# Layer norms of a decoder trunk: rows centred and scaled on VectorE, weight and bias put on behind the transpose by ScalarE

## The chip, the cores and the metric

One Trainium2 chip, one of its cores. The metric is the device time of the whole kernel in microseconds (us). The kernel before takes 889.16 us (median of 3 runs, 888.66 to 889.86).

## The reference, cut to what matters

Two layers of a decoder over 256 tokens of 1024 features, fp32. Each layer is a mixer (three kinds of attention, gated) and a dense SwiGLU FFN, and each is followed by a layer norm; one more norm stands in front.

```python
def _layer_norm(x, g, b):
    mu = jnp.mean(xf, axis=-1, keepdims=True)
    var = jnp.mean(jnp.square(xf - mu), axis=-1, keepdims=True)
    y = (xf - mu) * lax.rsqrt(var + LN_EPS)
    return (y * g + b).astype(x.dtype)
...
    x = _layer_norm(x, ln_in_g, ln_in_b)
    for l in range(DEPTH):
        mix = _mixer(x, w_in[l], b_f[l], w_pa[l], w_pb[l], w_pc[l], w_o[l])
        x = _layer_norm(DN_ALPHA * x + mix, ln1_g[l], ln1_b[l])
        ffn = _swiglu(x, w_gate[l], w_up[l], w_down[l])
        x = _layer_norm(DN_ALPHA * x + ffn, ln2_g[l], ln2_b[l])
```

The normed x is needed twice: turned (features on partitions) as the operand of the next matmuls, and as it is (tokens on partitions) for the residual sum.

## The kernel before, in words

The 256 tokens are two tiles of 128 (t = 0, 1). fp32 products are made of three matmuls on fp32r parts: hi x hi, lo weight x hi, hi weight x lo (line 1040). So each weight piece (128 partitions x up to 2048 columns, 1 MB) is loaded by SP into one of three `raw` buffers (line 666), cast by ScalarE into `w_hi` (line 760) and subtracted by VectorE into `w_lo` (line 856), in rings of five. SP waits for `lo_done` of the piece three before, ScalarE for the last matmul on the piece five before.

`write_plan` (line 128) writes one list of steps by hand, and every engine walks it in that order and does its own part of each step. A `hi` step is SP's load and ScalarE's cast; a `lo` step is VectorE's subtraction; `mm` puts out what `lo` steps its piece still lacks, one more, and, if a piece was freed, one `hi`. A `turn` step (line 142) is four TensorE transposes into a PSUM bank (line 1055), ScalarE's cast of the bank into `act_hi` (line 764) and VectorE's subtraction into `act_lo` (line 861). A norm is two steps on VectorE: `statistics` (lines 960 to 998: residual sum, bn_stats, three Newton steps for 1/sqrt) and `scale` (line 999: for each half row two passes, line 1003 with the weight vector and line 1006 with the bias vector, from `gain_bias`, which SP fills with both vectors broadcast over the partitions). `gain_bias` shares its memory with the attention's probabilities (`shared`).

The opening (lines 220 to 229): SP loads x0, x1, the identity, weight and bias rows of the first norm, then three pieces, then the tables. VectorE does the statistics of both tiles together, scales tile 0, does `w_lo` of piece 0, the two turns of tile 0, `w_lo` of piece 1, scales tile 1. The first two units of `w_in` (512 columns each) run tile by tile (line 341): both units for tile 0, and tile 1 is turned in between; then both units for tile 1. Behind them come the unit of 134 columns with the forget gate's logits (`forget`, lines 793 and 872; TensorE sums them up at line 1075) and the other units with the attention woven in.

The inner norms lie at seams: behind `w_o` (before the FFN) and behind `w_down` (before the next layer's `w_in`). There `second_norm` (line 203) puts tile 1's scaling and turns between tile 0's first four blocks of 12 matmuls. The last norm, behind layer 1's FFN, goes straight out.

Of the kernel before, what the change touches and what calls it, by code (L numbers as in the profile page):

```python
# [27 lines left out]
P = 128  # L28
# [12 lines left out]
NW = 512  # L41
# [28 lines left out]
def layer_pieces(layer, w):  # L70
# [12 lines left out]
    for c, (c0, width, _) in enumerate(QKV):  # L83
        for half in range(2):
            piece(("qkv", c, half), [(rows(w["w_in"], 4 * half, 4, c0, width), 0, width)], 4, width)
# [42 lines left out]
def write_plan(orders, base):  # L128
# [65 lines left out]

    def split_to(i):

        while lo_waiting and lo_waiting[0] <= i:
            split_lo()

    A, B, C, D, E, F = 1, 3, 4, 3, 2, 2  # L200


    def second_norm(blocks, piece0):

        if blocks == A:
            split_to(piece0 + D)
            scale(1)
        if blocks == B:
            turn_x(1, 0)
        if blocks == C:  # L210
            turn_x(1, 1)
# [4 lines left out]
    def turn_x(t, *halves):  # L216
        for j in halves:
            turned[t, j] = turn("x", 0, 4 * j, 4, t, "act", 4 * j, ("x", 2 * (norm_n[t] - 1) + j + 1))
# [14 lines left out]
    for layer, order in enumerate(orders):  # L233
# [91 lines left out]
        def qkv(c, t, halves, use, frees, tick_too):  # L325
            for half in halves:
                mm(at[("qkv", c, half)], t, ("act", 4 * half), [(use, 0, QKV[c][1], half == 0, half == 1)],
                   frees, turned[t, half], (use,) if half else ())
# [12 lines left out]
        for t in range(TT):  # L341
            for c in range(2):
                use0 = bank(2 * c + t)
                for half in range(2):
                    if t == 0 and layer:
                        second_norm(2 * c + half, at[("qkv", 0, 0)])
                    if t == 0 and layer == 0 and 2 * c + half == E:
                        turn_x(1, 0)
                    if t == 0 and layer == 0 and 2 * c + half == F:
                        turn_x(1, 1)  # L350
                    qkv(c, t, (half,), use0, t == TT - 1, False)
            if t == 0 and layer:
                second_norm(4, 0)
            if t == 0 and layer == 0 and 4 == E:
                turn_x(1, 0)
            if t == 0 and layer == 0 and 4 == F:
                turn_x(1, 1)
        for c in range(2, len(QKV)):
# [89 lines left out]
        for t in range(TT):  # L448
            for c in range(2):
                use = gu_bank()  # L450
                for half in range(2):
                    if t == 0:
                        second_norm(2 * c + half, at[("gu", 0, 0)])
                    gate_up(c, t, half, use, t == TT - 1)
                if t or c:
                    turn_hid(*((c - 1, t) if c else (1, t - 1)))
            if t == 0:
                second_norm(4, 0)
# [43 lines left out]
def trunk(nc, d):  # L502
# [9 lines left out]
    with ExitStack() as ctx:  # L512
# [27 lines left out]
        prob_t = sb("prob_t", [P, 2 * SEQ])  # L540
        y = sb("y", [P, TT, 384])
        act_fn = [sb(f"act_fn{s}", [P, 512]) for s in range(4)]
        merged = [sb(f"merged{t}", [P, D_MODEL]) for t in range(TT)]
        tables = sb("tables", [P, TABLE_COLS])
        cum_row = sb("cum_row", [P, SEQ], F32R)
        pick = sb("pick", [P, FOX_HEADS], F32R)
# [50 lines left out]
        gb_loaded = sem("gb_loaded")  # L597
        ident_loaded = sem("ident_loaded")
        tables_loaded = sem("tables_loaded")
        neg_abs_ready = sem("neg_abs_ready")  # L600
# [37 lines left out]
        def _(sp):  # L638
            def load_gain_bias(j):
# [5 lines left out]
                elif j:  # L645

                    sp.wait_ge(x_ready, 2 * TT * j)
# [4 lines left out]
            for t in range(TT):  # L652
                sp.dma_start(x[t][:, :], d["x"][t * P:(t + 1) * P, :]).then_inc(x_loaded[t], 16)
            sp.dma_start(tables[:, 0:P], d["tables"][:, 0:P]).then_inc(ident_loaded, 16)
            load_gain_bias(0)
            norms, put_off = 0, None
            for step in PLAN:
                if step[0] == "hi":
# [9 lines left out]
                    if put_off is not None:  # L668
                        put_off -= 1
                        if put_off == 0:  # L670
                            load_gain_bias(norms // TT)
                            put_off = None
                    if i == 2:

# [5 lines left out]
                                     ).then_inc(tables_loaded, 16)  # L680
                elif step[0] == "scale":
                    norms += 1
                    if norms % TT == 0 and (norms // TT) % 2 == 0 and norms // TT <= 2 * DEPTH:
                        put_off = RAW_SLOTS
                elif step[0] == "turn_p" and step[1]["last"]:
                    last_probs = step[1]["pt"]
                    put_off = RAW_SLOTS
            for t in range(TT):
# [49 lines left out]
        def _(act):  # L738
# [9 lines left out]
            for step in PLAN:  # L748
# [12 lines left out]
                elif kind == "turn":  # L761
                    _, src, buf, k0, nk, t, dst, dk, (b, n), _, idx = step
                    act.wait_ge(filled[b], n)
                    act.copy(hi[dst][:, dk:dk + nk, t * P:(t + 1) * P],  # L764
                             group_view(bank[b], nk, P)).then_inc(turn_hi, 1)
                elif kind == "spread":
# [66 lines left out]
        def _(dve):  # L833
# [17 lines left out]
            for step in PLAN:  # L851
# [6 lines left out]
                elif kind == "turn":  # L858
                    _, src, buf, k0, nk, t, dst, dk, (b, n), _, idx = step
                    dve.wait_ge(turn_hi, idx)  # L860
                    dve.tensor_tensor(lo[dst][:, dk:dk + nk, t * P:(t + 1) * P], group_view(bank[b], nk, P),  # L861
                                      hi[dst][:, dk:dk + nk, t * P:(t + 1) * P].bitcast(F32),
                                      ALU.subtract).then_inc(drained[b], 1)
                elif kind == "turn_qk":
# [95 lines left out]
                elif kind == "statistics":  # L960
# [27 lines left out]
                    for _ in range(3):  # L988
# [195 lines left out]
```

## Time and profile before

| what | value |
|---|---|
| median of 3 runs | 889.16 us (888.66 to 889.86) |
| the profiled execution | 889.12 us |
| its span, first to last instruction | 887.3 us |
| mean granted TensorE clock | 0.997 |
| TensorE matmul busy | 842.2 us (95%) |
| VectorE / ScalarE / GpSimd busy | 511.1 / 401.6 / 48.9 us |
| DMA | 149.35 MB, 168 GB/s over the span |

Times in the profile are us from the span's start. PE is TensorE, DVE VectorE, ACT ScalarE, SP the engine that issues the DMAs. A duration is that of one instruction; instructions of one engine overlap a little, so the distance between two starts is what a queue costs. An idle time in brackets is that of the engine just before the instruction, with what ended it.

### The profile page before, as it was taken

What the parts mean: (1) busy time and instruction counts of PE and PEld (TensorE: products, weight loads), DVE (VectorE), ACT (ScalarE), POOL (GpSimd) and SP (SyncE); (2) the same over time, 40 slices, a digit from 0 to 9 for tenths busy, and PEclk for the clock granted to TensorE, in tenths of its full rate; (3) what the DMA queues carried; (4) which work ended last, traced back from release to release, by engine and by line L of the source; (5) the groups of instructions that cost most, each with busy time, mean ns of one, the idle gap of its engine ahead of it and who ended that gap; (6) DMA issues with size and microseconds to landing.
All of it is one profiled execution on the core that took longest, in us unless ns stands there. A gap on an engine that the chain in (4) does not pass through costs nothing.

```text
span 887.3 us, 10728 instructions
## 1 busy us (share of the span) xinstructions
PE 842.2 (95%) x4216; PEld 696.1 (78%) x4216; DVE 511.1 (58%) x728; ACT 401.6 (45%) x536; POOL 48.9 (6%) x86
## 2 busy tenths in 40 slices
PE   3989999999998999999999899999999899999995
PEld 2867888888886888888878678888888688888884
DVE  6564454636787545445685535554858765445436
ACT  3565455544444444344337554654444354344330
POOL 0012151000000000000000222300000000000000
PEclk9999999999999999999999999999999999999998
DMA  9573424456546864664437342434663675665601
GB/s 321 167 243 110 143 72 146 140 188 221 192 135 205 260 194 158 208 194 160 153 108 236 120 143 83 135 127 154 210 220 118 234 237 190 190 190 177 202 0 49
DMA packets 93458, 149.35 MB, mean 168 GB/s; under 512 B 3424, under 2 KB 52832, under 8 KB 93408
## 3 DMA queue, kind: packets, MB, share of 16 engines
q1 hardware_dynamic: 93408, 148.66, 51.4%
q8 instruction: 35, 0.57, 0.3%
q14 instruction: 15, 0.12, 0.0%
HBM read 147.60 MB, written 1.05 MB: 168 GB/s over the span
## 4 chain that ended last, share of the span: by engine, by line
PE 84%; DVE 7%; ACT 3%; DMA 2%; POOL 2%; issue 1%; SPq 0%; POOLq 0%; ACTq 0%; DVEq 0%
PE bank L1040 74%; PE bank L1055 3%; PE bank L1099 3%; DVE w_lo L856 2%; DMA raw<-in_w_in 2%; PE bank L1131 2%; ACT w_hi L760 1%; PE bank L1119 1%; PE bank L1065 1%; POOL rope_cos L723 1%; ACT shared L813 1%; DVE stats L973 1%; DVE x L1006 1%; DVE x L970 1%; DVE x L1003 1%
## 5 line engine op out<-in xcount | busy, mean ns | idle before, releaser
L856 DVE TENSOR_TENSOR w_lo<-raw,w_hi 128x2048 fp32r<-128x2048 f32 (+3 forms) x142 | 307.6, 2171 | 88.9 <-ACT w_hi L760 88.5
L1040 PE MATMUL bank<-w_hi,act_hi 128*128 128x512 f32 (+2 forms) x864 | 343.1, 397 | 3.4 <-DVE act_lo L861 3.4
L1040 PE MATMUL bank<-w_hi,act_lo 128*128 128x512 f32 (+2 forms) x864 | 333.5, 386 | 0.0
L1040 PE MATMUL bank<-w_lo,act_hi 128*128 128x512 f32 (+2 forms) x864 | 332.3, 385 | 0.0
L760 ACT CAST w_hi<-raw 128x2048 fp32r<-128x2048 f32 (+3 forms) x142 | 257.5, 1814 | 146.7 <-PE bank L1040 122.6
L1040 PEld LDWEIGHTS bank<-w_hi,act_hi 128*128 128x128 f32 x864 | 163.3, 189 | 33.0 <-DVE act_lo L861 3.8
L1040 PEld LDWEIGHTS bank<-w_hi,act_lo 128*128 128x128 f32 x864 | 162.8, 188 | 32.9
L1040 PEld LDWEIGHTS bank<-w_lo,act_hi 128*128 128x128 f32 x864 | 163.4, 189 | 28.7
L1040 PE MATMUL bank<-w_hi,y_hi 128*128 128x512 f32 x240 | 95.2, 397 | 0.0
L1040 PE MATMUL bank<-w_hi,y_lo 128*128 128x512 f32 x240 | 93.7, 391 | 0.0
L1040 PE MATMUL bank<-w_lo,y_hi 128*128 128x512 f32 x240 | 93.6, 390 | 0.0
L861 DVE TENSOR_TENSOR y_lo<-bank,y_hi 128x256 fp32r<-128x256 f32 (+1 forms) x56 | 23.3, 440 | 57.2 <-ACT y_hi L764 57.2
L1040 PEld LDWEIGHTS bank<-w_hi,y_lo 128*128 128x128 f32 x240 | 45.1, 188 | 9.5
L764 ACT CAST y_hi<-bank 128x256 fp32r<-128x256 f32 (+1 forms) x56 | 20.0, 387 | 71.9 <-PE bank L1055 71.9
L1040 PEld LDWEIGHTS bank<-w_hi,y_hi 128*128 128x128 f32 x240 | 45.1, 188 | 9.2
L1040 PEld LDWEIGHTS bank<-w_lo,y_hi 128*128 128x128 f32 x240 | 45.2, 188 | 8.8
L958 DVE TENSOR_TENSOR act_fn<-act_fn,bank 128x256 f32<-128x256 f32 x44 | 18.5, 421 | 58.2 <-ACT act_fn L829 56.5
L813 ACT ACTIVATE shared<-shared,neg_max 128x128 f32<-128x128 f32 (+3 forms) x64 | 33.8, 529 | 31.1 <-DVE neg_max L926 15.9
L829 ACT ACTIVATE act_fn<-bank 128x256 f32<-128x256 f32 x44 | 16.9, 384 | 61.8 <-PE bank L1040 61.8
L914 DVE CUSTOM_DVE_ANT_0 shared<-bank,tables 128x128 f32<-128x128 f32 (+1 forms) x48 | 15.3, 355 | 50.8 <-PE bank L1107 26.8
L723 POOL TENSOR_TENSOR rope_cos<-stage,tables 128x128 f32<-128x128 f32 (+1 forms) x16 | 11.3, 706 | 491.6 <-ACT stage L781 491.6
L869 DVE TENSOR_TENSOR qk_lo<-bank,qk_hi 128x512 fp32r<-128x512 f32 (+1 forms) x24 | 14.4, 602 | 41.4 <-ACT qk_hi L787 41.4
(88 smaller groups left out, 533.4 us busy)
## 6 DMA issues: line engine op xcount, KB each, us to landing
raw<-in_w_in SPq DMA_DIRECT2D x48, 1024.0 KB, 5.2
raw<-in_w_gate SPq DMA_DIRECT2D x44, 512.0 KB, 3.9
raw<-in_w_up SPq DMA_DIRECT2D x44, 512.0 KB, 5.0
raw<-in_w_down SPq DMA_DIRECT2D x22, 1024.0 KB, 5.0
raw<-in_w_o SPq DMA_DIRECT2D x8, 1024.0 KB, 5.3
raw<-in_w_in SPq DMA_DIRECT2D x4, 768.0 KB, 4.4
raw<-in_w_pa SPq DMA_DIRECT2D x4, 768.0 KB, 4.4
raw<-in_w_pc SPq DMA_DIRECT2D x4, 768.0 KB, 4.5
```

Source lines behind the costliest of these rows:

```text
L723: link(pool.tensor_tensor(rc, v, c4, ALU.mult))
L760: act.copy(weights(w_hi, i, HI_SLOTS), weights(raw, i, RAW_SLOTS)).then_inc(hi_done, 1)
L764: act.copy(hi[dst][:, dk:dk + nk, t * P:(t + 1) * P], group_view(bank[b], nk, P)).then_inc(turn_hi, 1)
L813: act.activation(pr, pr, ACT.Exp, bias=neg_max[:, slot:slot + 1], scale=-1.0, accum_out=denom[:, slot:slot + 1]).then_inc(exp_done, 1)
L829: act.activation(act_fn[2 * (c % 2) + t][:, 0:256], bank[b][:, 0:256], ACT.Silu).then_inc(silu_done, 1)
L856: dve.tensor_tensor(weights(w_lo, i, HI_SLOTS), weights(raw, i, RAW_SLOTS), weights(w_hi, i, HI_SLOTS).bitcast(F32), ALU.subtract).then_in ...
L861: dve.tensor_tensor(lo[dst][:, dk:dk + nk, t * P:(t + 1) * P], group_view(bank[b], nk, P), hi[dst][:, dk:dk + nk, t * P:(t + 1) * P].bitca ...
L958: dve.tensor_tensor(a[:, 256:512], a[:, 0:256], bank[b][:, 256:512], ALU.mult).then_inc(drained[b], 1)
L1040: ins = pe.matmul(bank[use[0]][:, 0:width], a, w[:, k, c0:c0 + width], start=start and k == 0 and p == 0, stop=stop and k == nk - 1 and p ...
L1055: ins = pe.transpose(out[:, k * P:(k + 1) * P], source(src, buf, k0 + k, t), ident)
L1099: ins = pe.matmul(bank[b][:, off:off + w], a[g % 2][rows, q, t * P:(t + 1) * P], k[g % 2][rows, K_PAIR[br] + pair, 0:w], start=p == 0, sto ...
L1131: ins = pe.matmul(out[:, e * HEAD_DIM:(e + 1) * HEAD_DIM], prob_t[:, e * w + j * P:e * w + (j + 1) * P], values[g % 2][:, j, h * HEAD_DIM: ...
```

## The change

The inner norms and the first one only centre and scale the rows: one `tensor_scalar` pass per half on VectorE in place of two passes. Weight and bias vectors lie as columns in a new tile `norm_cols` (one DMA at the start from a new input), and ScalarE puts them on while it empties the transposes' bank: per turn four activations (Identity) with a per-partition scale and bias into a plain fp32 buffer, in place of one cast; VectorE then copies that buffer into `act_hi` and subtracts into `act_lo`. The residual needs the full norm too: a new step `affine` multiplies and adds the row vectors on VectorE, two passes of 1024 columns for each tile, placed after tile 1's use of the first units (layer 0: in the second unit; layer 1: behind each unit of tile 1; FFN: behind `down(0, 0)` and `down(0, 1)`).

In the opening, the first weight half comes as two pieces of two row blocks; x1 is loaded behind the second of them, the gain rows behind piece 5, the tables behind piece 6. Statistics are made per tile. The two first units of layer 0 run unit by unit instead of tile by tile, and tile 1 is turned just ahead of its first matmul. `second_norm` no longer puts out `lo` steps. The gain rows of even norms are loaded at FFN chunk 5.

```diff
+        if layer == 0 and c == 0:
+            for quarter in range(2):
+                piece(("qkv", 0, 0, quarter), [(rows(w["w_in"], 2 * quarter, 2, c0, width), 0, width)], 2, width)
+        for half in range(layer == 0 and c == 0, 2):
...
-    def second_norm(blocks, piece0):
-        if blocks == A:
-            split_to(piece0 + D)
+    def second_norm(blocks):
+        if blocks == 1:
             scale(1)
...
-    statistics({t: None for t in range(TT)}, 1)
+    def affine(t):
+        plan.append(("affine", t, (norm_n[t] - 1) // TT, turned[t, 1], count.next("affine")))
+    split_hi()
+    statistics({0: None}, 1)
     scale(0)
     split_hi()
     split_lo()
-    turn_x(0, 0, 1)
+    turn_x(0, 0)
+    split_lo()
+    turn_x(0, 1)
     split_hi()
+    statistics({1: None}, 1)
+    scale(1)
     split_lo()
-    scale(1)
-    for _ in range(HI_SLOTS - 2):
+    for _ in range(HI_SLOTS - 3):
         split_hi()
...
+        if layer == 0:
             for c in range(2):
+                for t in range(TT):
+                    if (c, t) == (0, 1):
+                        turn_x(1, 0, 1)
+                    use0 = bank(2 * c + t)
+                    for half in range(2):
+                        qkv(c, t, (half,), use0, t == TT - 1, False)
+                    if c == 1:
+                        affine(t)
+        else:
+            for t in range(TT):
+                for c in range(2):
...
+                    if t:
+                        affine(c)
...
         down(0, 0, False)
+        affine(0)
         down(0, 1, True)
+        affine(1)
         turn_hid(1, 1)
         for c in range(2, FFN_CHUNKS):
             use = [gu_bank() for _ in range(TT)]
+            if c == 5:
+                plan.append(("gain", 2 * layer + 2))
...
+                    if src == "x":
+                        if idx == 1:
+                            act.wait_ge(norms_loaded, 16)
+                        for k in range(nk):
+                            ins = act.activation(normed[dk // 4][:, k * P:(k + 1) * P],
+                                                 bank[b][:, k * P:(k + 1) * P], ACT.Identity,
+                                                 bias=norm_cols[:, buf, 1, dk + k:dk + k + 1],
+                                                 scale=norm_cols[:, buf, 0, dk + k:dk + k + 1])
+                        ins.then_inc(turn_hi, 1)
...
+                    full = group_view(bank[b], nk, P)
+                    if src == "x":
+                        full = group_view(normed[dk // 4], nk, P)
+                        link(dve.tensor_copy(out_hi, full))
+                    dve.tensor_tensor(out_lo, full, out_hi.bitcast(F32), ALU.subtract).then_inc(drained[b], 1)
...
+                elif kind == "affine":
+                    _, t, j, (b, n), idx = step
+                    dve.wait_ge(gb_loaded, 32 * (j + 1))
+                    dve.wait_ge(filled[b], n)
+                    link(dve.tensor_tensor(x[t][:, :], x[t][:, :], gain_bias[:, 0, :], ALU.mult))
+                    dve.tensor_tensor(x[t][:, :], x[t][:, :], gain_bias[:, 1, :], ALU.add).then_inc(affine_done, 1)
+                    dve.wait_ge(affine_done, idx)
                 elif kind == "scale":
                     _, t, idx = step
+                    if idx <= TT * 2 * DEPTH:
+                        for nh in range(2):
+                            xh = x[t][:, nh * NW:(nh + 1) * NW]
+                            dve.tensor_scalar(xh, xh, mean_var[:, t, 0:1], rstd[:, t:t + 1], ALU.subtract,
+                                              ALU.mult).then_inc(x_ready, 1)
+                        dve.wait_ge(x_ready, 2 * idx)
+                        continue
```

## Rows read from the trace of the kernel before

**Rows 1.** The page, busy us of each engine (share of the span), instructions.

```profile
PE 842.2 (95%) x4216; PEld 696.1 (78%) x4216; DVE 511.1 (58%) x728; ACT 401.6 (45%) x536; POOL 48.9 (6%) x86
```

**Rows 2.** The waits of PE: waiter, released by: us in total, times, longest.

```profile
PE bank L1055 <- DVE x L1006: 17.0, 5, 11.8
...
PE bank L1075 <- DVE logf_lo L890: 2.4, 2, 1.3
```

**Rows 3.** The timeline of PE in the opening: start us, us, engine, line, operation.

```profile
11.77 1.09 PE L1055 MATMUL bank<-tables,x 128*128 128x128 f32 x4 [11.77 <-DVE x L1006]
...
17.66 0.80 PE L1040 MATMUL bank<-w_hi,act_hi 128*128 128x512 f32 x1 [3.42 <-DVE act_lo L861]
...
21.24 0.52 PE L1040 MATMUL bank<-w_hi,act_lo 128*128 128x512 f32 x1
...
22.29 0.39 PE L1040 MATMUL bank<-w_hi,act_hi 128*128 128x512 f32 x1
...
24.80 0.40 PE L1040 MATMUL bank<-w_hi,act_lo 128*128 128x512 f32 x1
...
31.73 0.48 PE L1040 MATMUL bank<-w_hi,act_hi 128*128 128x512 f32 x1
...
43.34 0.31 PE L1040 MATMUL bank<-w_hi,act_hi 128*128 128x134 f32 x1
```

**Rows 4.** The timeline of DVE in the opening.

```profile
4.42 2.55 DVE L973 BATCH_NORM_STATS2 stats<-x 128x6 f32<-128x512 f32 x4 [4.42 <-DMA x<-in_x]
```

**Rows 5.** Groups by line and form: count, busy us, mean ns, idle before.

```profile
L764 ACT CAST act_hi<-bank 128x512 fp32r<-128x512 f32 x24 | 13.9, 589 | 36.2 <-PE bank L1055 36.2
...
L813 ACT ACTIVATE shared<-shared,neg_max 128x128 f32<-128x128 f32 x24 | 9.5, 395 | 5.7 <-DVE neg_max L914 5.7
...
L856 DVE TENSOR_TENSOR w_lo<-raw,w_hi 128x1024 fp32r<-128x1024 f32 x4 | 4.9, 1218 | 0.0
...
L979 DVE TENSOR_SCALAR var_eps<-mean_var 128x1 f32<-128x1 f32 x10 | 1.4, 152 | 0.3
...
L781 ACT COPY values<-bank 128x128 f32<-128x128 f32 x4 | 1.0, 278 | 0.0
```

**Rows 6.** The timeline at the norm before layer 0's FFN, DVE and PE.

```profile
247.61 0.69 DVE L973 BATCH_NORM_STATS2 stats<-x 128x6 f32<-128x512 f32 x1
...
250.37 0.75 DVE L1003 SCALAR_TENSOR_TENSOR x<-x,mean_var,shared 128x512 f32<-128x512 f32 x1
...
259.93 0.68 DVE L970 SCALAR_TENSOR_TENSOR x<-x,bank 128x512 f32<-128x512 f32 x1
...
266.92 0.75 DVE L1003 SCALAR_TENSOR_TENSOR x<-x,mean_var,shared 128x512 f32<-128x512 f32 x1
...
268.51 0.66 PE L1055 MATMUL bank<-tables,x 128*128 128x128 f32 x4 [1.65 <-DVE x L1006]
...
272.62 0.44 PE L1055 MATMUL bank<-tables,act_fn 128*128 128x128 f32 x2 [0.68 <-DVE act_fn L958]
```

**Rows 7.** The timeline of DVE ahead of the forget gate, layers 0 and 1.

```profile
50.22 0.42 DVE L869 TENSOR_TENSOR qk_lo<-bank,qk_hi 128x256 fp32r<-128x256 f32 x1 [0.89 <-ACT qk_hi L787]
...
471.23 2.29 DVE L856 TENSOR_TENSOR w_lo<-raw,w_hi 128x2048 fp32r<-128x2048 f32 x1 [1.24 <-ACT w_hi L760]
475.07 0.69 DVE L869 TENSOR_TENSOR qk_lo<-bank,qk_hi 128x512 fp32r<-128x512 f32 x1 [1.55 <-ACT qk_hi L787]
...
480.89 0.42 DVE L869 TENSOR_TENSOR qk_lo<-bank,qk_hi 128x256 fp32r<-128x256 f32 x1 [0.73 <-ACT qk_hi L787]
```

**Rows 8.** The timeline at the norm before layer 1's qkv units, DVE and PE.

```profile
464.07 0.69 DVE L861 TENSOR_TENSOR act_lo<-bank,act_hi 128x512 fp32r<-128x512 f32 x1 [0.35 <-ACT act_hi L764]
...
465.38 0.39 PE L1040 MATMUL bank<-w_hi,act_hi 128*128 128x512 f32 x1
```

**Rows 9.** Stretches behind the last matmul: busy us by engine, PEclk, DMA share, GB/s.

```profile
878.00:879.00 1.00, 0.31 (x2) 0.00 (x0) 1.00 (x2) 0.00 (x0) 0.00 (x0) 1.00 0.24 88
...
882.00:883.00 1.00, 0.00 (x0) 0.00 (x0) 0.96 (x2) 0.00 (x0) 0.00 (x0) 0.50 0.00 0
```

More of the change, by code:

```diff
@@ L326, in qkv @@
             for half in halves:
-                mm(at[("qkv", c, half)], t, ("act", 4 * half), [(use, 0, QKV[c][1], half == 0, half == 1)],
-                   frees, turned[t, half], (use,) if half else ())
+                if (layer, c, half) == (0, 0, 0):
+                    for quarter in range(2):
+                        mm(at[("qkv", 0, 0, quarter)], t, ("act", 2 * quarter),
+                           [(use, 0, QKV[0][1], quarter == 0, False)], frees, turned[t, 0])
+                else:
+                    mm(at[("qkv", c, half)], t, ("act", 4 * half), [(use, 0, QKV[c][1], half == 0, half == 1)],
+                       frees, turned[t, half], (use,) if half else ())
                 if tick_too and not (half == 1):
@@ L338, in qkv @@
                 qkv_done(c, t, use)
-        for t in range(TT):
+        if layer == 0:
             for c in range(2):
[L343 to L357, printed above, removed]
+                for t in range(TT):
[6 more added lines that the diff above has]
+                        affine(t)
+        else:
+            for t in range(TT):
+                for c in range(2):
+                    use0 = bank(2 * c + t)
+                    for half in range(2):
+                        if t == 0:
+                            second_norm(2 * c + half)
+                        qkv(c, t, (half,), use0, t == TT - 1, False)
+                    if t:
+                        affine(c)
+                if t == 0:
+                    second_norm(4)
         for c in range(2, len(QKV)):
@@ L452, in write_plan @@
                     if t == 0:
-                        second_norm(2 * c + half, at[("gu", 0, 0)])
+                        second_norm(2 * c + half)
                     gate_up(c, t, half, use, t == TT - 1)
@@ L651, in _, with load_x @@
             last_probs = None
-            for t in range(TT):
+            def load_x(t):
                 sp.dma_start(x[t][:, :], d["x"][t * P:(t + 1) * P, :]).then_inc(x_loaded[t], 16)
+            load_x(0)
             sp.dma_start(tables[:, 0:P], d["tables"][:, 0:P]).then_inc(ident_loaded, 16)
-            load_gain_bias(0)
-            norms, put_off = 0, None
+            sp.dma_start(norm_cols[:, :, :, :].rearrange("p j a k -> p (j a k)"), d["norms"]
+                         ).then_inc(norms_loaded, 16)
+            put_off, put_off_norm = None, 0
             for step in PLAN:
@@ L680, in _ @@
                                      ).then_inc(tables_loaded, 16)
[L681 to L684, printed above, removed]
+                elif step[0] == "gain":
+                    load_gain_bias(step[1])
                 elif step[0] == "turn_p" and step[1]["last"]:
                     last_probs = step[1]["pt"]
-                    put_off = RAW_SLOTS
+                    put_off, put_off_norm = RAW_SLOTS, put_off_norm + 1 + (put_off_norm > 0)
             for t in range(TT):
@@ L763, in _ @@
                     act.wait_ge(filled[b], n)
-                    act.copy(hi[dst][:, dk:dk + nk, t * P:(t + 1) * P],
-                             group_view(bank[b], nk, P)).then_inc(turn_hi, 1)
+                    if src == "x":
[7 more added lines that the diff above has]
+                        ins.then_inc(turn_hi, 1)
+                    else:
+                        act.copy(hi[dst][:, dk:dk + nk, t * P:(t + 1) * P],
+                                 group_view(bank[b], nk, P)).then_inc(turn_hi, 1)
                 elif kind == "spread":
@@ L1177 @@
     arrays["in_tables"] = constant_tables()
+    vectors = [inputs["ln_in_g"], inputs["ln_in_b"]]
+    for layer in range(DEPTH):
+        for name in ("ln1_g", "ln1_b", "ln2_g", "ln2_b"):
+            vectors.append(inputs[name][layer])
+    arrays["in_norms"] = np.ascontiguousarray(np.concatenate(
+        [np.asarray(v).reshape(KT, P).T for v in vectors[:4 * DEPTH]], axis=1))
     for name, a in arrays.items():
```

32 lines of the change are left out of this document (17 added, 15 removed).

## The prediction

> **What bounds the kernel now.** I read the busy shares first, then TensorE's list of waits, then the timeline of the opening and of the four places where TensorE stops. TensorE is busy 842 of 887.3 us, VectorE 511 and ScalarE 402 [rows 1]: the time is TensorE's own work plus the idle time it cannot avoid, about 45 us. The waits that this change can touch are those for the scaled x, 17.0 us in five waits, 11.8 of them before the first transpose, and those for the forget gate, 2.4 us in two [rows 2]. In the opening the reader should see two things: the first matmul on weights starts at 17.66, behind an idle of 3.42, and from there TensorE runs without a gap to the 134-column unit at 43.34 [rows 3]. So the opening costs 17.66 us, and everything after it only shifts with it.
>
> The profiled execution took 889.12 us for a span of 887.3; the median of the three runs is 889.16, so the sum below is made on 889.1. A measurement of this kernel can tell about 0.2%, 1.8 us, from no change.
>
> **Prices.** The steps in sight: a w_lo pass of a full piece 2.29, of half a piece 1.22; a [128,512] act_lo 0.69; statistics of one tile from the end of its second bn_stats to the scaling 2.07 (248.30 to 250.37), with two bn_stats before that 3.4 in all [rows 5 to 8].
>
> *VectorE's new one-source passes* (the scaling with `tensor_scalar`, the copy into act_hi): no row has a wide one. Upper end: the two-source rows, 0.69, or 0.75 with a per-partition operand; lower end: the fixed cost of a one-column `tensor_scalar`, 0.15 [rows 5, 6]. One stream is read in place of two, so I take the middle, 0.42 for the copy and 0.5 for a scaled half (two per-partition operands). The Trainium skill (VectorE: DVE Perf Modes, section "Mode 2×_2P") says that a one-source fp32 pass in SBUF runs at two elements a cycle, which would give 0.42 and the same sum; no run here shows it.
>
> *ScalarE's turn of x*: one cast of 512 columns, 0.59, becomes four activations of 128 columns with a per-partition scale and bias. Lower end: four plain copies of 128, each starting 0.11 before the last ends, 3 x 0.17 + 0.28 = 0.79. The nearest row is an activation of 128 with one per-partition operand, 0.395, hence 3 x 0.285 + 0.395 = 1.25, which I take. Upper end: the second operand costs as much again as the first (0.117): 3 x 0.4 + 0.51 = 1.7 [rows 5].
>
> So a turn, from filled bank to act_lo, goes from 0.59 + 0.69 to 1.25 + 0.42 + 0.05 + 0.69: 1.13 longer. A scaled half goes from 1.53 (two passes) to 0.5.
>
> **Part 1, the opening, +1.25.** x0 still lands at 4.42 [rows 4] as it is still first in SP's queue. Behind it SP now issues ident, the norm vectors and the two half pieces, 0.42 each, then x1; half a megabyte takes 1.3 at most (today x1, right behind x0, is there when the third bn_stats wants it at 5.7 [rows 4]), so the quarters land near 6.2 and 7.6, x1 near 9 and piece 2 near 12, all before VectorE wants them. The gain and bias rows leave the front and are not needed before VectorE's first `affine`, at about 37; the tables, now behind piece 6, are first wanted by POOL and VectorE behind the 134-column unit.
> VectorE: statistics of tile 0 to 7.8, halves scaled at 8.3 and 8.8, w_lo of quarter 0 to 10.1. TensorE's first four transposes end at 9.5 (1.09, as now [rows 3]); ScalarE 10.8; VectorE 12.0. The first matmul starts at 12.05, 5.6 earlier. What is late next is VectorE, whose order is fixed by the plan: w_lo of quarter 1 to 13.2, second turn to 14.4, then `statistics` and `scale` of tile 1 (3.4 + 1.0) to 18.9, and only then w_lo of piece 2, to 21.1. TensorE has done the two quarters, twelve matmuls, in 4.6 (17.66 to 22.29 now [rows 3]), at 16.65: it idles 4.5. Piece 2 takes 2.73 to 23.9. Now tile 1 is transposed directly before it is used, where today a whole unit of tile 0 stands between: transposes to 24.75, ScalarE first copies out unit 0 of tile 0 and is done with the first half at 26.0, VectorE at 27.2. A second idle of 2.5. From 27.25 there are 72 matmuls at 0.228 (eleven steps from 22.29 to 24.80 [rows 3]) and three groups of qk transposes (0.9) to the 134-column unit: 44.6. Today it is 48 matmuls (10.94) and two groups from 31.73 to 43.34 [rows 3]. The 5.6 gained are given back and 1.25 more.
>
> **Part 2, `affine` ahead of the forget gate, +1.6 and +1.8.** Each `affine` is two [128,1024] passes on VectorE, 2 x 1.22 + 0.06 = 2.5 [rows 5], two per norm. In the qkv units they stand in VectorE's queue ahead of w_lo passes, and these ahead of the gate, for which TensorE waits already [rows 2]. In layer 0 VectorE is idle just 0.89 between the third qk_lo and the gate [rows 7]: 2.5 - 0.89 = 1.6 later. In layer 1 both `affine` fall into a stretch with 1.24 + 1.55 + 0.73 idle [rows 7]: at least 5.0 - 3.5 = 1.5; as the last of these waits can't be filled fully, up to 2.1; I take 1.8. SP is not held by this: it waits for `affine` only ahead of gain loads that are asked for at FFN chunk 5.
>
> **Part 3, the inner norms, 0, +1.0, 0.** Tile 0's second turn ends 1.13 later, 0.3 more because the w_lo pass before it starts behind the first turn. Tile 1's statistics stand directly behind it on VectorE (259.93 [rows 6]) and start 1.45 later; the cheaper scaling gives 1.0 back, so x1 is 0.45 later than 268.51. In the FFN norms (layers 0 and 1) the second half comes 1.5 nearer to the first, which takes away the wait of 0.68 for act_fn behind it [rows 6]: 0 in sum. In the norm before layer 1's qkv [rows 8] there is no later wait to take it from: 0.5, and the second turn of tile 1 (act_lo done at 464.07 + 0.69, first wanted by the matmul at 465.38) has 0.62 to spare and needs 1.13: 0.5 more. `affine` in the FFN (2 x 2.5) lies behind w_lo passes that are some four pieces ahead of TensorE, and VectorE is 58% busy [rows 1]: nothing. If that lead were gone each would cost up to 2.5. The gain loads of the norms behind the FFN move from the norm before to FFN chunk 5 on SP's queue, 0.9 of issue in front of weight pieces that VectorE frees early: nothing. The last norm keeps its old code.
>
> **Sum:** 1.25 + 1.6 + 1.8 + 0 + 1.0 + 0 = 5.65; 889.12 + 5.65 = 894.8 us. With ScalarE at its low end the opening is +0.25, the FFN norms -0.4 each, the qkv norm 0: 892.0. VectorE's one-source passes at their ends move the sum by about 3 either way. The forecast's own range is 892 to 898.
>
> **Rivals.**
> *Both operands are paid (898.5).* ScalarE's four activations take 1.7: opening +2.15, FFN norms +0.9 each, qkv norm +2.05, gate 3.4: +9.4. For it: one operand's 0.117 shows in the rows [rows 5]; against it: a second is nowhere seen. The Trainium skill (ScalarE: Activation LUTs, section "What ACT_TABLE_LOAD costs") says that each such operand adds about 93 ns; the trace agrees for the first. Chance 0.15.
> *The clock falls in the new idle (896.5).* TensorE's clock has the levels 1.2 and 2.4 GHz. After the last matmul the granted clock is 1.00 at 878 to 879 and 0.50 at 882 to 883 [rows 9], and TensorE's idle ahead of piece 2 is 4.5. At the start nine matmuls ran at the lower of its two levels (3.58 us to 21.24, [rows 3]) where 0.228 each is 2.05: about 1.6 more, and a little for the transposes behind them. Chance 0.10.
> *Level (888.6).* VectorE's backlog is worked off unseen, so that the gate is no later (0 for 3.4), and ScalarE is at its low end: +0.25 - 0.8 = -0.5. For it: VectorE's 58%. Against: the gate is waited for today. Chance 0.13.
> *Faster (886.2): VectorE keeps up in the opening.* Neither of the two idles (4.5 + 2.5) comes: 1.25 - 7.0 = -5.75; without a backlog the first gate is not late (0 for 1.6); 1.0 + 1.8 stay: -2.95. It decides whether w_lo of piece 2 is done by 16.65 instead of 21.1. For it: the first matmul comes 5.6 earlier. Against it: the plan puts 4.4 us of tile 1 ahead of that pass. Chance 0.14.
>
> **Numbers.** The forecast has 0.48. Slower by over 0.2%: 0.48 + 0.15 + 0.10 = 0.73; within: 0.13; faster: 0.14. The range 888.0 to 900.5 takes in all but the faster case and some 0.05 above (dear operands and clock together).
>
> **What would show it.** Right: first matmul on weights near 12; an idle of about 4.5 on TensorE ahead of L1040, released by w_lo L856, and one of 2.5 released by act_lo; the 134-column unit near 44.6; waits for logf_lo of 3 in place of 1.3 and 1.1; four Identity rows of about 0.4 per turn. Wrong: no TensorE gap between 12 and 40, or `affine` passes that end with the gate no later.

## The result, and the profile after

Slower by 1.1%: 898.54 us (median of 4 runs, 898.10 to 901.62) against 889.15, ratio 1.0112 [1.0089, 1.0136]. The profiled execution took 898.35 us, its span 896.6 (before 887.3): 9.3 more, where the prediction's sum was 5.65.

The first rows of the page of the changed kernel, then TensorE's waits (line, what it waited for: us in total, times, longest):

```profile
PE 847.4 (95%) x4216; PEld 697.9 (78%) x4216; DVE 522.4 (58%) x745; ACT 416.4 (46%) x585; POOL 48.9 (5%) x86
```

```profile
PE bank L1108 <- DVE x L1049: 13.4, 4, 8.3
PE bank L1118 <- POOL stage L752: 8.7, 8, 1.6
PE bank L1128 <- DVE logf_lo L929: 6.6, 2, 4.2
PE bank L1093 <- DVE act_lo L902: 5.2, 4, 2.4
PE bank L1093 <- DVE w_lo L892: 3.4, 1, 3.4
```

Beside [rows 2]: the wait for the first scaled x is 8.3 in place of 11.8. The waits for the forget gate (`logf_lo`) went from 2.4 to 6.6, and waits for `w_lo` and `act_lo` stand in the opening. TensorE's timeline (start, duration; in brackets the idle time before, with what ended it) shows where:

```profile
12.19 0.80 PE L1093 MATMUL bank<-w_hi,act_hi 128*128 128x512 f32 x1 [1.98 <-DVE act_lo L902]
12.79 0.63 PE L1093 MATMUL bank<-w_lo,act_hi 128*128 128x512 f32 x1
...
17.05 0.59 PE L1093 MATMUL bank<-w_hi,act_lo 128*128 128x512 f32 x1
21.07 0.77 PE L1093 MATMUL bank<-w_hi,act_hi 128*128 128x512 f32 x1 [3.43 <-DVE w_lo L892]
21.64 0.63 PE L1093 MATMUL bank<-w_lo,act_hi 128*128 128x512 f32 x1
...
23.77 0.63 PE L1093 MATMUL bank<-w_hi,act_hi 128*128 128x512 f32 x1
24.20 0.44 PE L1093 MATMUL bank<-w_lo,act_hi 128*128 128x512 f32 x1
24.48 0.39 PE L1093 MATMUL bank<-w_hi,act_lo 128*128 128x512 f32 x1
...
28.84 0.50 PE L1093 MATMUL bank<-w_hi,act_hi 128*128 128x512 f32 x1 [2.40 <-DVE act_lo L902]
...
60.12 0.38 PE L1128 MATMUL bank<-upper_r,logf_hi 128*128 128x256 f32 x1 [2.46 <-DVE logf_lo L929]
...
463.42 0.66 PE L1108 MATMUL bank<-tables,x 128*128 128x128 f32 x4 [1.72 <-DVE x L1049]
...
471.11 0.50 PE L1093 MATMUL bank<-w_hi,act_hi 128*128 128x512 f32 x1 [0.65 <-DVE act_lo L902]
...
495.48 0.58 PE L1128 MATMUL bank<-upper_r,logf_hi 128*128 128x256 f32 x1 [4.17 <-DVE logf_lo L929]
```

Against [rows 3, 6, 8]: the first weight matmul is 5.5 us earlier (12.19 for 17.66). Then TensorE stops twice, for 3.43 and 2.40, and the matmuls behind the first stop start 0.427 apart again (seven starts, 21.64 to 24.20), where at the higher level they start 0.228 apart. The windows of TensorE (window: its length, busy time (matmuls), granted clock as a share of 2.4 GHz, DMA share, GB/s) say the same of the clock, here and behind the 4.17 of layer 1:

```profile
20.00:22.00 2.00, 0.93 (x2) 0.72 0.02 1
22.00:24.00 2.00, 2.00 (x6) 0.50 1.02 259
24.00:26.00 2.00, 2.00 (x12) 0.93 0.96 275
495.00:497.00 2.00, 1.52 (x6) 0.58 1.01 379
497.00:499.00 2.00, 2.00 (x7) 0.57 0.05 18
```

ScalarE's casts ahead of layer 1's gate wait longer for their raw pieces; the first row is of the kernel before, the other two of the changed kernel:

```profile
478.69 1.91 ACT L760 CAST w_hi<-raw 128x2048 fp32r<-128x2048 f32 x1 [1.29 <-DMA raw<-in_w_in]
...
483.53 1.91 ACT L786 CAST w_hi<-raw 128x2048 fp32r<-128x2048 f32 x1 [2.06 <-DMA raw<-in_w_in]
487.62 1.91 ACT L786 CAST w_hi<-raw 128x2048 fp32r<-128x2048 f32 x1 [2.18 <-DMA raw<-in_w_in]
```

The groups by form (count | busy us, mean ns of one | idle before) give the new operations:

```profile
L794 ACT ACTIVATE y<-bank,norm_cols 128x128 f32<-128x128 f32 x32 | 12.1, 457 | 17.5 <-PE bank L1108 17.5
...
L1042 DVE TENSOR_TENSOR x<-x,shared 128x1024 f32<-128x1024 f32 x8 | 9.8, 1225 | 0.3
L1041 DVE TENSOR_TENSOR x<-x,shared 128x1024 f32<-128x1024 f32 x8 | 9.7, 1217 | 0.0
L1049 DVE TENSOR_SCALAR x<-x,mean_var,rstd 128x512 f32<-128x512 f32 x16 | 8.0, 543 | 0.2
...
L901 DVE CAST act_hi<-y 128x512 fp32r<-128x512 f32 x8 | 3.4, 426 | 13.7 <-ACT y L794 13.7
```

To compare kernels, the span is cut at five starts read from TensorE's timeline of each profiled run: the first weight matmul, the 134-column unit and the first score matmul of layer 0, the same two of layer 1. Stretch B is the opening's matmuls, C and E hold the forget gates, D holds the first two inner norms, F the third. All runs of the study stand here (us; A to F are of the one profiled execution, the time is the median of all executions, the ratio is against the kernel before beside it):

| kernel | A: to first matmul | B: to 134 cols | C: to scores | D: to 134 cols, layer 1 | E: to scores | F: to the end | time | ratio [95%] |
|---|---|---|---|---|---|---|---|---|
| before | 17.66 | 25.68 | 17.46 | 413.37 | 17.20 | 395.93 | 889.15 | |
| after | 12.19 | 34.21 | 18.58 | 415.07 | 20.35 | 396.20 | 898.54 | 1.0112 [1.0089, 1.0136] |
| 1 no affine | 12.36 | 34.29 | 16.06 | 415.09 | 17.18 | 396.12 | 895.09 | 1.0063 [1.0046, 1.0080] |
| 2 tile order | 12.21 | 31.64 | 19.54 | 415.12 | 21.46 | 396.23 | 898.35 | 1.0099 [1.0083, 1.0116] |
| 3 w_lo first | 12.09 | 33.18 | 18.71 | 415.10 | 21.48 | 396.14 | 898.40 | 1.0100 [1.0085, 1.0115] |
| 4 both orders | 12.27 | 28.67 | 19.09 | 415.10 | 20.97 | 396.20 | 895.62 | 1.0064 [1.0049, 1.0079] |
| 5 affine early | 12.16 | 34.67 | 16.00 | 415.08 | 21.91 | 396.18 | 897.94 | 1.0099 [1.0084, 1.0114] |
| 6 one copy | 12.43 | 33.86 | 18.64 | 412.03 | 20.45 | 394.89 | 893.69 | 1.0045 [1.0029, 1.0062] |
| 7 keep busy | 13.12 | 34.35 | 18.60 | 415.07 | 19.35 | 396.21 | 897.62 | 1.0094 [1.0079, 1.0109] |
| 8 old inner norms | 13.09 | 36.80 | 18.71 | 413.37 | 17.18 | 395.85 | 895.91 | 1.0069 [1.0054, 1.0084] |
| 9 combined | 12.53 | 28.70 | 17.31 | 413.38 | 17.39 | 395.89 | 886.81 | 0.9975 [0.9966, 0.9984] |
| 10 combined, split | 12.21 | 30.34 | 19.43 | 413.39 | 17.19 | 395.84 | 890.11 | 1.0008 [0.9998, 1.0017] |
| 11 both early | 12.56 | 28.67 | 17.26 | 415.09 | 17.46 | 396.16 | 889.26 | 1.0002 [0.9991, 1.0013] |
| 12 busy opening | 12.10 | 34.30 | 18.59 | 415.08 | 18.89 | 396.14 | 896.01 | 1.0069 [1.0052, 1.0086] |

So the 9.3 are: opening (A + B) +3.06, gate of layer 0 (C) +1.12, inner norms (D + F) +1.97, gate of layer 1 (E) +3.15.

### The profile page after: what moved, and what is told of

The parts are those of the page before. It is cut to its first block, busy times and chain, and to the rows that moved or that the text cites. A ratio compares the mean times of both kernels' runs of the same rounds, so it can differ in the third digit from the quotient of the medians.

```text
span 896.6 us, 10812 instructions
## 1 busy us (share of the span) xinstructions
PE 847.4 (95%) x4216; PEld 697.9 (78%) x4216; DVE 522.4 (58%) x745; ACT 416.4 (46%) x585; POOL 48.9 (5%) x86
## 4 chain that ended last, share of the span: by engine, by line
PE 82%; DVE 9%; ACT 3%; issue 2%; POOL 2%; DMA 1%; SPq 0%; POOLq 0%; DVEq 0%; ACTq 0%
PE bank L1093 72%; DVE w_lo L892 3%; PE bank L1152 3%; PE bank L1108 2%; PE bank L1184 2%; DMA raw<-in_w_in 1%; PE bank L1118 1%; PE bank L1172 1%; DVE act_lo L902 1%; POOL rope_cos L749 1%; ACT shared L849 1%; DVE stats L1012 1%; ACT y L794 1%; DVE x L1009 1%; DVE act_hi L901 1%
```

## The experiments

**Run 1: the affine passes left out.**

```diff
-                    link(dve.tensor_tensor(x[t][:, :], x[t][:, :], gain_bias[:, 0, :], ALU.mult))
-                    dve.tensor_tensor(x[t][:, :], x[t][:, :], gain_bias[:, 1, :], ALU.add).then_inc(affine_done, 1)
...
```

> The two VectorE passes of every affine are left out (the residual goes on without the norms' weight and bias, so part of the computation is missing); all else is the changed kernel's. Theory Q (VectorE's in-order queue: what the plan puts ahead of a w_lo pass or ahead of the forget sum is paid by TensorE): the waits of the forget sum for logf_lo fall from 2.46 and 4.17 us to about 1.3 and 1.1, the opening up to the 134-column unit is late only by the rest (one affine(0) stands ahead of a later w_lo pass, so 46.40 becomes at best 46.0); the time is 898.4 - 1.1 - 3.1 = 894.2. Rival W (layer 1's gate is late because the raw weight slots come free late and the DMA lands late, not because of affine): layer 1's wait stays at 3 or more and the time is 897. Rival H (affine in the feed-forward part costs as well): under 893.

C lost 2.52, E 3.17, nothing else moved by more than 0.2; the span is 5.5 shorter. Layer 0's gate is no longer waited for at all, layer 1's for 1.09. H falls: the eight passes in the FFN cost nothing (D and F stay). W (late transfers whatever `affine` does) falls too: without `affine` ScalarE waits for a raw piece once there, 1.27, as before the change (1.29). The median fell by only 3.4: the profiled execution is the fastest of four (892.87, mean clock 0.995), the others took 894.57 to 895.75 at 0.990 to 0.992.

**Runs 2, 3 and 4: the order of the opening.** Run 2 puts back tile by tile, run 3 moves one `split_lo()`, run 4 does both:

```diff
+    split_lo()
     statistics({1: None}, 1)
     scale(1)
-    split_lo()
...
-            for c in range(2):
-                for t in range(TT):
-                    if (c, t) == (0, 1):
+            for t in range(TT):
+                for c in range(2):
+                    if (c, t) == (1, 0):
                         turn_x(1, 0, 1)
...
```

In runs 2 and 4 layer 0's affine passes stand behind each unit of tile 1.

> Only the order of the first four units in layer 0 is put back: tile 0 does two units before tile 1 begins, and tile 1 is turned between them; the affine passes move behind tile 1's units. Theory Q: the wait of 2.40 for act_lo ahead of tile 1 goes, as a unit of tile 0 (two pieces, 16 matmuls, 3.6 us) covers tile 1's turn, but VectorE still has piece 3's w_lo passes behind tile 1's statistics; so 134-column unit 1 to 2.4 earlier, 896 to 897.4. Rival K (the clock, TensorE at its lower level after the idle, sets the opening): no more than 0.5 gained, 898. Rival Z (the order of the units is what hides piece 3's late w_lo, so putting it back moves the idle to that piece): 898 to 899, with a new wait for w_lo of 2 or more behind the first unit.

> One line moves: the w_lo pass of the second half of the first qkv piece goes ahead of tile 1's statistics and scaling on VectorE. Theory Q: the idle of 3.43 ahead of that piece goes to 0 to 0.5 (w_lo is done by about 15.6), tile 1's scaling ends 2.3 later, which moves the rest to the wait ahead of tile 1's transposes (2.40 becomes up to 4.5); sum 0 to 1.5 gained, 897 to 898.4. Rival K (clock): as TensorE goes on without a stop it reaches its full level by about 18 and the seven slow matmuls behind the idle go: 1.4 more, 895.6. Rival W (the weights land late): the idle stays at 3 or more.

> Both edits: w_lo of the second half piece ahead of tile 1's statistics, and tile 0's two units ahead of tile 1's. Theory Q: both idles of the opening shrink (3.43 to under 0.5, 2.40 to under 1) with a new one for w_lo of the next piece (behind tile 1's statistics, about 22.5 at the earliest) of some 3; the 134-column unit starts 3 to 4 earlier, near 43, and the time is 894.5 to 895.5. Rival K (clock): a gain only as far as slow matmuls go, up to 2: 896.5. Rival Z (VectorE's total work in the opening sets it, whatever its order): the 134-column unit stays within 0.5 of 46.4.

B lost 2.57, 1.03 and 5.54: together more than the sum. TensorE's windows of run 3 and of run 4:

```profile
22.00:24.00 2.00, 0.00 (x0) 0.62 0.24 96
24.00:26.00 2.00, 0.00 (x0) 0.50 0.88 266
26.00:28.00 2.00, 1.62 (x4) 0.50 1.01 241
```

```profile
22.00:24.00 2.00, 0.55 (x3) 1.00 0.23 94
24.00:26.00 2.00, 2.00 (x10) 1.00 0.75 213
26.00:28.00 2.00, 2.00 (x10) 1.00 1.04 281
```

Run 3 took the idle ahead of the second half piece away and got it back ahead of tile 1 (4.93), with the clock at 0.50 behind it. Run 2 kept the idle of 3.38 and its slow matmuls. Only run 4 has no idle above 1.76 between the first weight matmul and the gate's wait, and no slow stretch there behind its first matmuls. So the order of the opening is the cause (run 4's rival Z falls), and a fall of the clock makes a long idle dearer. All three took longer than the changed kernel in C and E (0.1 to 1.1). In run 2 both gates' waits grew (3.26 and 4.62), in run 4 the first (2.94); in run 3 they did not (2.46 and 4.08), but the granted clock is 0.50 behind both. Their part in E is within what that stretch varies by (see runs 7 and 12). The times of runs 2 and 3 did not move by what can be measured; theory Q's times were missed in run 2 and, by 0.1, in run 4, though B lost more than it said there.

**Run 5: affine moved earlier in the queue.**

```diff
                     if (c, t) == (0, 1):
                         turn_x(1, 0, 1)
+                        affine(0)
...
+                    if (c, t) == (0, 1):
+                        affine(1)
```

In layer 1 likewise: the first behind tile 1's turns, the second behind its first unit.

> The affine passes keep their work and move earlier in VectorE's queue in both layers: the first right behind tile 1's turns, the second behind tile 1's first unit. Run 1 (no affine) has the forget gate 2.5 us sooner after the 134-column unit in layer 0 and 3.2 in layer 1. Theory Q (a place in the queue is what costs; VectorE idles between the first units): of these 2.5 and 3.2 at least 2 each come back, the waits for logf_lo fall to 1.3 to 2 and the time to 894 to 895.5. Rival V (VectorE has no time to spare anywhere ahead of the gate, its backlog is only moved): the waits stay within 0.5 of 2.5 and 4.2, and 898. Rival Y (moved ahead of w_lo passes it opens a new TensorE wait of 2 or more between tile 1's first and second unit): 897 to 899.

Half a hit: C lost 2.58, all of it, but E did not fall (21.91). ScalarE's casts into `w_hi` in layer 1 of this run show why (a row's bracket: the idle before, ended by the landing of the raw piece):

```profile
475.09 1.92 ACT L788 CAST w_hi<-raw 128x2048 fp32r<-128x2048 f32 x1 [0.15 <-PE bank L1095]
...
481.51 1.91 ACT L788 CAST w_hi<-raw 128x2048 fp32r<-128x2048 f32 x1 [2.18 <-DMA raw<-in_w_in]
...
485.72 1.91 ACT L788 CAST w_hi<-raw 128x2048 fp32r<-128x2048 f32 x1 [2.31 <-DMA raw<-in_w_in]
```

`affine(1)` still stands ahead of the w_lo pass of the 536-column piece (475.59, in run 1 at 472.90 on VectorE). That pass frees the raw buffer that SP waits for: SP issues the next load at 476.34, right behind it (run 1: 473.63). The load lands late, and ScalarE waits 2.18 for it and 2.31 for the one behind; in run 1 it waits once, 1.27. So half of rival V holds: layer 1's gate wait stayed at 4.41. Time 897.94: not less than the changed kernel's by what can be measured.

**Run 6: ScalarE's four activations become one copy.**

```diff
-                        for k in range(nk):
-                            ins = act.activation(normed[dk // 4][:, k * P:(k + 1) * P],
-                                                 bank[b][:, k * P:(k + 1) * P], ACT.Identity,
-                                                 bias=norm_cols[:, buf, 1, dk + k:dk + k + 1],
-                                                 scale=norm_cols[:, buf, 0, dk + k:dk + k + 1])
+                        ins = act.copy(normed[dk // 4], bank[b][:, :])
```

> ScalarE's four activations of a turn become one plain copy of 512 columns (the norms' weight and bias are left out of what TensorE reads, so part of the computation is missing). Theory S (ScalarE's 1.50 per turn against 0.59 is what the opening and the qkv norm of layer 1 pay, where no later wait takes it): first matmul 0.9 earlier, the 134-column unit 1.5 to 2 earlier, the stretch from the second scaled x to layer 1's 134-column unit 16.6 becomes 15.7 or less, the other norms no change; 894.5 to 895.5. Rival Q0 (VectorE's queue alone is late, the turns lie beside it): the first matmul is earlier, all else within 0.5, time 898. Rival N (the inner feed-forward norms pay too): under 894.

Rival N (893.69; here the norms' weight and bias are left out of what TensorE reads): D lost 3.04 and F 1.31, so all three inner norms pay for the four activations. In D, the FFN norm loses 0.86 (first scores to tile 1's second transposes) and the norm ahead of layer 1 the other 2.18. The opening gained nothing that shows in A. There the first weights landed later in this run (ScalarE's first cast at 8.37, after: 7.20), and VectorE does their w_lo ahead of the turn. The idle ahead of tile 1 fell from 2.40 to 1.48, but the one ahead of the second half piece was 4.44, with more slow matmuls behind it, and B shows 0.35 of that. Compared with before (D 413.37, F 395.93), the cheap scaling with one plain copy would gain 2.4; the four activations cost 4.35.

**Runs 7 and 12: unread matmuls in TensorE's idles.**

```diff
+            def keep_busy(n):
+                for _ in range(n):
+                    pe.matmul(bank[5][:, 0:P], ident, ident, start=True, stop=True)
```

> TensorE gets matmuls on the identity matrix whose results nobody reads, in the waits alone: 8 ahead of the first transposes, 12 ahead of the second half piece, 6 and 12 ahead of the two forget sums; nothing else changes. In the changed kernel the granted clock is 0.50 from about 21 to 24.3 and again at 495 to 499, behind waits of 3.43 and 4.17. Theory K (the clock adds to what a wait costs): granted clock 1.00 in those stretches, the second half piece's twelve matmuls take 2.7 in place of about 4.2, the 134-column unit starts 1.4 earlier, the gate loses 0.2 to 1 more; 896 to 897. Rival 0 (the clock's fall lies under later waits for VectorE anyway): no stretch moves by more than 0.3, 898.4.

> Run 7 moved the clock's fall from the idle ahead of the second half piece to the idle ahead of tile 1. Here the unread matmuls stand in both idles (12 ahead of the second half piece, 8 ahead of tile 1's first piece) and nowhere else. Theory K: no matmul between 20 and 46 runs at the lower level, the stretch from the first weight matmul to the 134-column unit falls from 34.2 to 32.3 to 32.9; layer 1's gate is as in the changed kernel; 896.5 to 897.3. Rival 0 (the stretch is set by VectorE, the slow matmuls lie beside its waits): 34 or more, 898.4.

In run 7 the second half piece ran at full level (2.85 us for its twelve matmuls, 4.33 after), and tile 1's first matmul came 15.16 behind the first weight matmul, where the changed kernel has 16.65: 1.5 less, near theory K's 1.4. Then the clock fell behind tile 1's idle of 2.40, and the slow matmuls (28.94 to 31.50) took it back. In run 12 the fall stayed where the changed kernel has it, behind 2.8 us of unread matmuls and an idle of 1.81. TensorE of run 12:

```profile
16.33 2.84 PE L1079 MATMUL bank<-tables 128*128 128x128 f32 x24
20.98 0.47 PE L1102 MATMUL bank<-w_hi,act_hi 128*128 128x512 f32 x1 [1.81 <-DVE w_lo L892]
...
22.04 0.63 PE L1102 MATMUL bank<-w_lo,act_hi 128*128 128x512 f32 x1
```

B stayed (34.35, 34.30): neither profiled execution held the clock through the opening. Yet all four executions of run 12 (895.88 to 896.92) lie below the changed kernel's four, and the profiled one is the slowest of them. In it the 1.5 gained are in E, where nothing was changed; where the other three gained is not shown. Run 7's four (897.42 to 898.45) can't be told from the changed kernel's. What a fall costs a whole stretch is shown by runs 9 and 10 below; what makes the clock fall or stay is left open.

E has the same layer 1 in the changed kernel and in runs 2, 3, 4 and 12, and it varies from 18.89 to 21.48 (run 6, with cheaper turns, and run 7, with unread matmuls at the gate, lie between). In run 12 one transfer landed 1.44 earlier than in the changed kernel (ScalarE's cast at 486.18, after: 487.62), the gate's wait was 2.81, and the clock did not fall. So the passes' price in E is 1.7 to 4.3 in these executions, falls of the clock included, and 3.15 is one draw of it.

**Run 8: the old inner norms, with the changed opening.** Inner scaling, cast and gain loads are those of before, and `affine` is left to the first norm.

> The changed kernel's opening and first norm with the three inner norms as before the change (two VectorE passes with gain and bias per scaled half, one cast per turn, no affine there). Theory Q with S: layer 0 as in the changed kernel, opening 46.4 and its gate 18.6 behind; the stretch from the first inner norm to layer 1's 134-column unit loses 1.8, layer 1's gate 3.15; so 898.4 - 5.3 = 893. Rival G (the late gain loads on SP's queue cost by themselves): part of the 5.3 stays, 895 or more. Rival L (the inner norms' changes gain something elsewhere that goes with them): 894 to 896, with a stretch that is longer than the changed kernel's.

D, E and F are those of before to within 0.1, so G and L fall, though the median of 895.91 lies in their ranges. In the profiled execution (896.83, the slowest of four) the opening is 3.5 longer than in the changed kernel: the first weights landed 0.9 later (ScalarE's first cast at 8.08, after: 7.20), and B has slow matmuls behind both idles. The fastest execution took 893.57, where 893 had been put.

**Runs 9, 10 and 11: versions that keep what paid.** Run 9 is run 4's order, run 8's inner norms, and both of layer 0's affine passes in a row, with the gain rows loaded one piece earlier for them; run 10 has `affine(1)` behind tile 1's first unit and loads the gain rows where the changed kernel does; run 11 is run 9 with the changed inner norms, layer 1's two affine passes also in a row.

```diff
                     if (c, t) == (1, 0):
                         turn_x(1, 0, 1)
+                        affine(0)
+                        affine(1)
```

> The change with what the runs so far showed to cost taken out: w_lo of the second half piece ahead of tile 1's statistics, tile 0's two units ahead of tile 1's, both affine passes of the first norm right behind tile 1's turns (gain rows one piece earlier on SP), and the three inner norms as before the change. Theory Q with S and K: the 134-column unit near 41 (43.34 before the change), the stretch to the first scores 16.1 to 17.5, the inner norms and layer 1's gate as before the change, so 2.5 to 3.5 less than before: 885.6 to 886.7, faster than both kernels. Rival V (both affine passes in a row hold up the w_lo passes behind them, as in run 5's layer 1): the 134-column unit at 43 or later, 888 to 890. Rival K2 (an idle of 2 or more ahead of it drops the clock): a stretch at granted clock 0.50, 887.5 to 889.

> As run 9, but the second affine stands behind tile 1's first unit and the gain rows load where the changed kernel loads them. Theory Q: VectorE's idle of 2.6 and 3.3 in run 4 (27.6 to 30.2 and 32.4 to 35.7) take one affine of 2.5 each, 885.6 to 886.5, no worse than run 9. Rival V: the second affine delays the 536-column w_lo passes and the raw slots behind them, the gate's wait is 2.5 or more: 888.

> Run 9's opening with the changed kernel's inner norms (no part of the old ones), and layer 1's two affine passes also in a row right behind tile 1's turns, where VectorE idles 3.7 in run 1 (468.8 to 472.6). Theory Q: in layer 1 the two passes (4.9) overrun that idle by 1.2, the gate waits about 1.1 + 1.2, no clock falls behind it; the inner norms keep their 1.8 and the end its 0.35; so run 9 plus 2.2 to 3.5: 889 to 890.3. Rival W (whatever stands there, a later w_lo pass frees a raw slot late and the transfers behind it land late): layer 1's wait stays at 3 to 4.4 with ScalarE waiting 2 or more for raw transfers twice, 891 to 892.5. Rival L (the inner norms as changed cost nothing once the gate is right): 887.

Run 9 is faster than both kernels, than the one before by 2.5 us (theory Q had put 2.5 to 3.5). Its waits for the gate are those of before:

```profile
PE bank L1104 <- DVE x L1045: 8.3, 1, 8.3
...
PE bank L1124 <- DVE logf_lo L925: 2.5, 2, 1.3
PE bank L1089 <- DVE act_lo L898: 2.3, 1, 2.3
PE bank L1089 <- DVE w_lo L888: 1.8, 1, 1.8
```

Run 10 lost what run 9 won, 3.3 us, and only C's part of it, 2.12, goes with the place of the pass: its second affine came between a qk_lo and two w_lo passes (VectorE at 37.65), the gate waited 3.17, and the clock fell behind it. The other part, 1.64 in B, comes ahead of that pass. Behind the same idle of 1.76, run 10 (first two rows) goes on with slow matmuls up to 26.69 and run 9 (last two) does not:

```profile
23.41 0.50 PE L1090 MATMUL bank<-w_hi,act_hi 128*128 128x512 f32 x1 [1.76 <-DVE w_lo L889]
...
24.13 0.63 PE L1090 MATMUL bank<-w_hi,act_lo 128*128 128x512 f32 x1
...
23.67 0.47 PE L1089 MATMUL bank<-w_hi,act_hi 128*128 128x512 f32 x1 [1.76 <-DVE w_lo L888]
...
24.21 0.40 PE L1089 MATMUL bank<-w_hi,act_lo 128*128 128x512 f32 x1
```

The granted clocks from 24 to 26 are 0.50 (run 10) and 1.00 (run 9). Runs 4 and 11 have the idle of 1.76 too and stay at 1.00, with B at 28.67 as in run 9. So one fall costs the whole opening 1.6 here. Rival V named the wait (2.5 or more) rightly and theory Q did not; neither had the time. Run 11 settles run 5's question: with both passes done by 469.55, ahead of the 536-column w_lo, E is 17.46 (before the change 17.20), and ScalarE waits for raw transfers only 0.70 and 0.74. So rival W falls there: the pass may stand in layer 1, if it is done ahead of that w_lo. What is left against run 9 is 1.71 in D and 0.27 in F, the price of the changed inner norms; the median differs by 2.45.

## Why the prediction was right or wrong

The sign and the places were right; the sum was 3.7 too small. The wide range, 888.0 to 900.5, held the time; the forecast's own, 892 to 898, missed it by 0.5. The 3.7 are 1.8 too little in the opening, 0.9 in the gates (0.5 too much in layer 0, 1.35 too little in layer 1) and 1.0 in the inner norms.

- **Opening, +1.25: measured +3.06.** The steps on VectorE came as put: first matmul 12.19 (12.05), w_lo of the second half piece done at about 21.07 (21.1), its idle released by w_lo, the second by act_lo (2.40, put at 2.5). What failed is "TensorE has done the two quarters, twelve matmuls, in 4.6" and "Piece 2 takes 2.73": they took 5.4 and 4.33. All twelve matmuls of the quarters ran slowly, where nine had been, but that only ate into the idle (3.43 for 4.5). The 1.6 behind it were added. This is the rival *the clock falls in the new idle*, which had a chance of 0.10: its opening, 1.25 + 1.6 = 2.85, is near the 3.06. (Its 1.6 was read a little short: the 3.58 up to 21.24 cover the steps of eight matmuls and not nine, so the rows gave 1.8.) Runs 2 to 4 show that the idle goes with the order.
- **Affine ahead of the forget gate, +1.6 and +1.8: measured +1.12 and +3.15.** The mechanism was right (run 1: 2.52 and 3.17 are the passes' own). In layer 0 the price of 2.5 was right, and the cover was 1.40 (run 1's C against the kernel before) in place of 0.89. In layer 1 the failing step is "both `affine` fall into a stretch with 1.24 + 1.55 + 0.73 idle". Of these 3.5, the changed kernel's VectorE still idles 1.65 (0.37 and 1.28, both for ScalarE's `qk_hi`). A w_lo pass that starts late behind `affine` frees its raw buffer late, so the load, ScalarE's cast and the `qk_hi` behind that cast come late too. The time is not filled but moved: ScalarE waits 2.06 and 2.18 for raw transfers, before the change once 1.29. Runs 5 and 11 have the same passes and differ by the place: E is 21.91 and 17.46. The prediction cleared SP of waiting for `affine`, and did not follow SP's wait for `lo_done`.
- **Inner norms, 0, +1.0, 0: measured -0.14, +1.84 and, with the end, +0.27.** (D is cut at the transposes of tile 1's second half in layer 0's FFN.) Right in form: the FFN norms nearly give on ScalarE what they gain on VectorE, and the norm ahead of layer 1 pays. A turn's four activations take 1.50, neither 1.25 nor 1.7; each starts about 0.35 after the one before, where 0.285 had been put. By the prediction's own two ends for that norm (1.0 at 1.25, 2.05 at 1.7) this makes some 0.6 of the 0.84 that were missing, an estimate. A further 0.33 of them comes up before the norm, between the two norms' transposes; run 6, with one copy, does not have it. Run 6 shows what each side is worth.
- **Prices.** The one-source copy took 0.426 (taken: 0.42), a scaled half 0.54 (0.5), an activation with two operands 0.46. The second operand adds 0.06 to 0.07 to the 0.395 of an activation with one, and not 0.117 again. The prediction's estimate of 0.42 for the copy, from the page VectorE: DVE Perf Modes of the Trainium skill, section "Mode 2×_2P", agrees with this trace.
- **The rivals.** *Both operands are paid* gave 898.5 and the run 898.35, by chance: its opening was +2.15 and its gate terms 3.4, not 3.06 and 4.27, and it had 3.85 for the norms, where 1.97 was paid. *Level* fell with both gates later and the four activations above their low end. *VectorE keeps up* fell with the idle at 21.07. Run 4's order nearly makes it true for the opening (40.94 to the 134-column unit, 43.34 before).

## What to carry to other kernels

A pass that is moved to an engine with idle time is free only where nothing behind it in that queue is waited for. Follow it one ring further: a late split frees its buffer late, the next load starts late, and the wait shows up on the engine that reads the load. A first matmul that comes 5.5 us earlier is worth nothing if the next tile's statistics then stand ahead of the next weights: the queue has to be put in order with it (run 9, 0.9975 of the time before). And when a forecast adds an idle to TensorE, give the slow matmuls behind it (about 1.6 us a fall in this case) a chance of their own: the same idle had them in some runs and not in others.

## What the hardware showed that was not expected

The same idle has two prices. Behind 2.40 to 2.46 the clock stayed at 1.00 in the changed kernel (at 28.84 and 60.12) and fell to 0.50 in other runs (run 7 behind tile 1's 2.40, run 3 at the gate behind 2.46). Behind 1.76 in the opening it stayed at 1.00 in runs 4, 9 and 11 and fell to 0.50 in run 10. What decides it no run here shows. In the opening the granted clock reads 1.00 from 12 to 17, while the matmuls start 0.427 apart, as they do later under 0.50: there the spacing tells the level, and the row does not.
